# Packed constant transfers and a block compression with stationary token blocks, in an eight-core layer kernel

## The chip, the cores and the metric

The kernel runs as one program on the 8 cores of one Trainium2 chip (trn2). Each core has TensorE (PE; its weight loads are shown as PEld), VectorE (DVE), ScalarE (ACT), GpSimd (POOL) and SyncE (SP), and 16 DMA engines that its queues share. The metric is the device time of the slowest core in microseconds (us). Lower is better.

## The reference

One layer of a hybrid block over 256 tokens of width 2048. Three attention branches (differential, block-sparse, memory) read projections of x; their outputs go through up-projections with gates, an output projection and a norm; then a layer of 16384 experts, of which each token and head takes 16. The part that the change rewrites is the compression of the block-sparse branch, in which every block of 32 tokens (stride 16, so 15 blocks, 4 groups, keys and values apart) becomes one key and one value:

```python
def compress(raw, pe, w1, w2):
    blk = raw[:, :, cidx] + pe
    return jax.nn.gelu(blk.reshape(B, B_GROUPS, n_c, CMP_LEN * B_DH) @ w1) @ w2

k_cmp = compress(kv[0, 0], cmp_pe[0], cmp_w1[0], cmp_w2[0])
v_cmp = compress(kv[0, 1], cmp_pe[1], cmp_w1[1], cmp_w2[1])
```

So w1 is 2048 x 256 and w2 is 256 x 64, for keys and for values; there are 4 x 15 = 60 blocks of each.

## The kernel before, in words

Every core takes 32 of the 256 tokens. All weights come from DRAM as one stream of 176 slots of 1 MiB (128 rows of 8 KiB), in the order of the list STREAM, into a ring of 7 slots (RING). SP issues them (L343): slot n waits until PE has multiplied slot n - 7. A slot is light when only the core's own 32 tokens go through it (L610, L667, L712, L811, L953; four 32-column groups of the array work side by side), and heavy when it makes keys or values of all 256 tokens (L648, L651). A heavy slot passes ACT, which copies its high part (high, L388, in two halves), then POOL, which subtracts to get the low part (L360), then PE. The 28 heavy slots stand three or four light ones apart.

Ahead of the stream, SP issues x transposed in four quarters of its rows (x_t, 128 rows of 16 KiB, 4 KiB of each at a time, L337) and the core's own tokens (xq, L338). ACT issues thirteen other transfers before its first computation (L390 to L397): the bias table, one-hot rows, gate weights, the identity matrix, the memory (2 MiB in rows of 16 KiB) and eight constants, of which lambda and the subln weights are one DRAM row read 128 times. Four x_t semaphores, and one each for xq, the first four, the memory and the eight late ones, tell who may start. DVE writes a mask row into the table (L985).

The compression runs after heavy slot 24 (v 8). Its slots are cmp 0 to 3. With w1 stationary (128 x 128 pieces) and the 60 blocks moving (L801), PE makes the hidden rows transposed, 128 hidden x 60 blocks, keys and values side by side, in PSUM banks 6 and 7. The next light slots are wv_mem 0 to 3 (L811). In ACT's program, the GELU of the hidden rows (L515) stands behind high(25), the two copies of heavy slot v 9, which lies in the stream behind wv_mem 3. PE then waits for the GELU (s_hid) and multiplies with w2 (L825, L828) before it goes on to the heavy slot v 9, wv_mem 4 to 7, the scores against compressed keys (L835) and the transposes of the memory branch's output (L841, recorded at L625), which wait for an ACT copy that stands behind high(26).

After the stream, expert rows come by indirect DMA from two tables (L374) into a nest of twelve 1 MiB buffers (NEST), the same in both kernels: 32 gathers for the dot products (DVE, L1228), 32 for the mix (PE, L969).

Of the kernel before, what the change touches and what calls it, by code (L numbers as in the profile page):

```python
# [32 lines left out]
P = 128  # L33
T = 256
TT = T // P
ROWS = T // CORES
# [72 lines left out]

def rel_buckets():  # L110
# [8 lines left out]
def build(nc, x_t, xq_t, x_own, mem_t, stream, w_gate, tab, onehot, lam, subln, pe_cols, w2, keys_t,  # L119
          ln_params, identity, same_row, row_id, band_id, cmp_mask, iota16, u_tab, v_tab, out):  # L120
    ctx = ExitStack()
    with ctx:
# [55 lines left out]
        tab_sb = at(O_RAW + 1440, HEADS, BUCKETS + 1)  # L178
# [4 lines left out]
        hid_cmp = at(O_RAW, 2 * 2 * 64).rearrange("p (h k n) -> p h k n", h=2, k=2)  # L183

# [14 lines left out]
        xq = small(DC * ROWS).rearrange("p (c r) -> p c r", c=DC)  # L199
# [7 lines left out]
        ident, same = small(P), small(P)  # L207
        delta = small(ROWS)
        iota = small(TOPK)
        subln_sb = small(A_DV)  # L210
        pe_sb = small(32).rearrange("p (k l) -> p k l", k=2)
        cmask = small(2 * N_CMP).rearrange("p (k n) -> p k n", k=2)
        w2_sb = small(256).rearrange("p (k h n) -> p k h n", k=2, h=2)
# [19 lines left out]
        def scratch(n):  # L233
# [40 lines left out]
        s_xt = [sem(f"x_t_landed_{q}") for q in range(4)]  # L274
        s_xhi, s_xlo = sem("x_high_ready"), sem("x_low_ready")
        s_xq, s_first, s_const, s_mem, s_late = (sem(n) for n in (
            "own_x_t_landed", "first_constants_landed", "constants_landed", "memory_landed",
            "late_constants_landed"))
        s_fill, s_mask = sem("constants_filled"), sem("mask_bias_filled")
# [22 lines left out]
        s_pair, s_win, s_hid, s_w2, s_bd = (sem(n) for n in (  # L302
            "raw_paired", "windows_ready", "cmp_hidden_ready", "cmp_kv_ready", "cmp_kv_copied"))
# [29 lines left out]
        @block.sync  # L333
        def _(sp):
            for q in range(4):
                part = slice(q * 1024, (q + 1) * 1024)
                sp.dma_start(xt[:, part], x_t[:, part]).then_inc(s_xt[q], 16)  # L337
            sp.dma_start(xq, xq_t).then_inc(s_xq, 16)  # L338
            for n in range(SLOTS):
                if n >= RING:  # L340

                    sp.wait_ge(s_used, n - RING + 1)
                sp.dma_start(ring[n % RING], stream[n]).then_inc(s_ring[n % RING], 16)  # L343
            sp.wait_ge(s_norm, 2)
            sp.dma_start(out, final).then_inc(s_out, 16)
            sp.wait_ge(s_out, 16)
# [31 lines left out]
        def _(act):  # L378
# [38 lines left out]
            for q in range(4):  # L417
                part = slice(q * 1024, (q + 1) * 1024)
                act.wait_ge(s_xt[q], 16)
# [179 lines left out]
        def _(pe):  # L599
# [58 lines left out]
            pe.wait_ge(s_xq, 16)  # L658
            for n in range(12):
                for name, i in LIGHT_1[n]:  # L660
# [9 lines left out]
                    if (name, i) == ("q_mem", 7):  # L670

                        pe.wait_ge(s_first, 4 * 16)
                        pe.wait_ge(s_mask, 1)
# [116 lines left out]
            for i in range(6):  # L790
                if i in HEAVY_4:
                    heavy(*HEAVY_4[i])
                for name, k in LIGHT_4[i]:
                    if name == "cmp":
                        kv = k // 2
                        pe.wait_ge(s_utc, 4)
                        pe.wait_ge(s_win, 2 * B_GROUPS)
                        w = landed(name, k).rearrange("p (l n) -> p l n", l=8)
                        for l in range(8):
                            for h in range(2):  # L800
                                last = pe.matmul(ps[:, 6 + h, 64 * kv:64 * kv + 60], w[:, l, h * P:(h + 1) * P],  # L801
                                                 windows[:, kv, 8 * (k % 2) + l, :], start=k % 2 + l == 0,
                                                 stop=k % 2 == 1 and l == 7)
                        last.then_inc(s_used, 1)
                    elif name == "wv_mem":
                        if k == 0:
                            pe.wait_ge(s_gsig[1], 1)
                        w = landed(name, k).rearrange("p (c n) -> p c n", c=2)
# [112 lines left out]
            pe.wait_ge(s_const, 8 * 16)  # L921
# [53 lines left out]
        def _(dve):  # L975
# [9 lines left out]
            dve.memset(tab_sb[BUCKETS:BUCKETS + 1, :], NEG).then_inc(s_mask, 1)  # L985


# [7 lines left out]
            dve.wait_ge(s_const, 8 * 16)  # L995
# [339 lines left out]
```

## Time and profile before

| | us |
|---|---|
| median of 3 runs | 793.68 |
| lowest, highest | 792.96, 795.58 |
| the profiled execution: device time | 791.09 |
| the profiled execution: span of its slowest core (core 2) | 789.3 |
| the profiled execution: spans of all cores | 782.9 to 789.3 |

The rows further down come from the profiled execution, times from the start of its core's span; its device time is 1.8 us over its span. The profile has a page (busy time, the span in 40 slices, DMA queues, the chain that ended last, costly groups, DMA issues), and a trace that answers finer questions: stretches of time, the timeline, DMA queues of a stretch, waits. A percentage of a queue is the time that its packets took, over 16 engines and the stretch.

### The profile page before, as it was taken

Reading aid. Unit: us, or ns where it says so; the run is one execution under the profiler, and the core shown is the slowest. Engines: PE = TensorE matmul, PEld = TensorE weight load, DVE = VectorE, ACT = ScalarE, POOL = GpSimd, SP = SyncE. Lnnn points to the kernel's source line nnn. Section 1 sums busy time; section 2 is a strip of 40 time slices with the busy share of each in tenths; the row PEclk is TensorE's granted clock in tenths of the full one; section 3 lists DMA queues with packets and bytes.
Section 4 is the critical chain, followed back from the end, with each engine's and each line's share of the span. In section 5 each row is a group of like instructions: output and inputs, shape, how many; then the busy total and the mean of one; then the engine's idle time right before and its main releaser. Section 6 shows DMA issues by size and latency. Waiting matters only on the chain.

```text
span 789.3 us, 7613 instructions; the slowest of 8 cores (782.9 to 789.3 us)
## 1 busy us (share of the span) xinstructions
PE 490.2 (62%) x3339; PEld 265.8 (34%) x3339; DVE 160.5 (20%) x274; ACT 112.7 (14%) x185; POOL 223.3 (28%) x127
## 2 busy tenths in 40 slices
PE   0268787987977987977969577566550000165664
PEld 0057565766754744545845211002210000000000
DVE  0210100010001061200322000001219997600001
ACT  0121312122212123111413101001001000000000
POOL 0042424244524222422222000000053887332300
PEclk9998889999999998988989756555755555555555
DMA  8999999999999999999999999999999999999995
GB/s 250 271 331 335 338 320 335 325 348 333 296 341 344 346 342 318 350 344 344 333 331 344 345 339 324 336 353 340 337 333 334 343 341 335 331 343 341 339 335 207
DMA packets 38305, 259.99 MB, mean 329 GB/s; under 512 B 4799, under 2 KB 6268, under 8 KB 7292
## 3 DMA queue, kind: packets, MB, share of 16 engines
q1 hardware_dynamic: 26208, 187.18, 70.7%
q0 software_dynamic: 9216, 67.11, 24.8%
q10 hardware_dynamic: 2848, 5.21, 2.2%
q8 instruction: 26, 0.43, 0.2%
q14 instruction: 7, 0.06, 0.0%
HBM read 259.20 MB, written 0.29 MB: 329 GB/s over the span
## 4 chain that ended last, share of the span: by engine, by line
DMA 59%; PE 26%; POOL 8%; ACT 2%; DVE 2%; issue 2%; SPq 0%; POOLq 0%; DVEq 0%; ACTq 0%
DMA raw_ring<-in_stream 42%; DMA main<-in_v_tab,work 9%; PE ps L651 7%; PE ps L648 6%; PE ps L610 5%; DMA work<-in_v_tab,work 4%; POOL low_ring L360 4%; DMA main<-in_u_tab,work 4%; POOL raw_ring L374 2%; PE ps L801 2%; ACT high_weights L388 2%; POOL main L374 2%; PE ps L953 1%; PE ps L730 1%; PE ps L625 1%
## 5 line engine op out<-in xcount | busy, mean ns | idle before, releaser
L360 POOL TENSOR_TENSOR low_ring<-raw_ring,high_weights 128x1024 fp32r<-128x1024 f32 x56 | 131.5, 2368 | 286.5 <-ACT high_weights L388 286.5
L610 PE MATMUL ps<-raw_ring,main 128*32 128x512 f32 x832 | 127.9, 721 | 39.2 <-DMA raw_ring<-in_stream 38.0
L651 PE MATMUL ps<-split_x,high_weights 128*128 128x256 f32 x512 | 107.9, 312 | 40.0 <-POOL low_ring L360 40.0
L651 PEld LDWEIGHTS ps<-split_x,high_weights 128*128 128x128 f32 x512 | 91.6, 219 | 53.5 <-issue 49.6
L969 PE MATMUL ps<-raw_ring,main 128*32 128x512 f32 x144 | 33.0, 1007 | 117.0 <-DVE main L1232 96.3
L388 ACT ACTIVATE high_weights<-raw_ring 128x1024 fp32r<-128x1024 f32 x56 | 56.5, 1050 | 278.4 <-DMA raw_ring<-in_stream 260.1
L651 PE MATMUL ps<-split_x,low_ring 128*128 128x256 f32 x256 | 79.0, 309 | 0.0
L648 PE MATMUL ps<-high_weights,split_x 128*128 128x512 f32 x192 | 61.7, 449 | 23.2 <-POOL low_ring L360 23.2
L374 POOL DMA_INDIRECT main<-in_u_tab,work x9 | 16.6, 1848 | 172.5 <-DVE work L1212 157.0
L610 PEld LDWEIGHTS ps<-raw_ring,main 128*32 128x32 f32 x832 | 21.8, 118 | 114.2 <-DMA raw_ring<-in_stream 80.1
L651 PEld LDWEIGHTS ps<-split_x,low_ring 128*128 128x128 f32 x256 | 56.0, 219 | 0.0
L648 PEld LDWEIGHTS ps<-high_weights,split_x 128*128 128x128 f32 x192 | 41.1, 219 | 38.7 <-POOL low_ring L360 14.9
L969 PEld LDWEIGHTS ps<-raw_ring,main 128*32 128x32 f32 x144 | 3.5, 136 | 145.2 <-DVE main L1232 96.8
L388 ACT ACTIVATE main<-ps 128x256 f32<-128x256 f32 (+5 forms) x63 | 24.6, 419 | 122.2 <-PE ps L625 38.2
L1228 DVE CUSTOM_DVE_ANT_0 main<-raw_ring,main 128x2048 f32<-128x2048 f32 x17 | 39.0, 2292 | 4.9 <-DMA raw_ring<-in_u_tab,work 3.0
L953 PE MATMUL ps<-raw_ring,main 128*32 128x256 f32 x256 | 24.6, 534 | 18.1 <-DMA raw_ring<-in_stream 18.1
L648 PE MATMUL ps<-low_ring,split_x 128*128 128x512 f32 x96 | 33.2, 431 | 0.0
L374 POOL DMA_INDIRECT raw_ring<-in_v_tab,work x18 | 22.9, 1273 | 30.8 <-PE ps L969 23.2
L1154 DVE SCALAR_TENSOR_TENSOR main<-main,ps 128x512 f32<-128x512 f32 x2 | 1.4, 686 | 143.3 <-PE ps L969 95.0
L374 POOL DMA_INDIRECT raw_ring<-in_u_tab,work x17 | 28.0, 1645 | 5.2 <-issue 4.9
L667 PE MATMUL ps<-raw_ring,main 128*32 128x256 f32 x128 | 9.7, 445 | 28.1 <-DMA raw_ring<-in_stream 28.1
L969 PE MATMUL ps<-main 128*32 128x512 f32 x72 | 17.3, 1053 | 8.5 <-DMA main<-in_v_tab,work 8.5
(175 smaller groups left out, 374.9 us busy)
## 6 DMA issues: line engine op xcount, KB each, us to landing
raw_ring<-in_stream SPq DMA_DIRECT2D x176, 1024.0 KB, 16.3
work<-in_x_t SPq DMA_DIRECT2D x4, 512.0 KB, 8.7
main<-in_mem_t ACTq DMA_DIRECT2D x1, 2048.0 KB, 21.0
main<-in_keys_t ACTq DMA_DIRECT2D x1, 1024.0 KB
main<-bias_rows ACTq DMA_DIRECT2D x4, 192.0 KB, 17.9
main<-in_w_gate ACTq DMA_DIRECT2D x1, 384.0 KB
raw_ring<-in_v_tab,work POOLq DMA_INDIRECT x18, 35.1
raw_ring<-in_u_tab,work POOLq DMA_INDIRECT x17, 25.7
```

The lines of the kernel that those rows point to most:

```text
L360: pool.tensor_tensor(ring_lo[slot][:, part], ring[slot][:, part], w_hi[:, part].bitcast(F32), ALU.subtract).then_inc(s_split, 1)
L374: pool.indirect_dma_start(nest[m % NEST], None, table, bass.IndirectOffsetOnAxis(ap=pick_u[:, m % PICKS:m % PICKS + 1], axis=0)).then_inc( ...
L388: return act.activation(dst, src, ACT.Copy, **kw)
L610: last = pe.matmul(ps[ROWS * j:ROWS * (j + 1), bank, :], rows_t, w[:, BAND * j:BAND * (j + 1)], start=first, stop=final)
L625: last = pe.transpose(ps[:, bank, s * P:(s + 1) * P], src[:, s * P:(s + 1) * P], ident)
L648: last = pe.matmul(ps[:, 2 + t, :], x[:, 4 * (i % 4) + c, t * P:(t + 1) * P], w[:, c, :], start=first and i % 4 + c == 0, stop=final and i ...
L651: last = pe.matmul(ps[:, 2 + at_n % 2, 0:T], w[:, c, :], x[:, c, :], start=first and c == 0, stop=final and c == DC - 1)
L667: last = pe.matmul(ps[ROWS * j:ROWS * (j + 1), 4, 0:M_DH], xq[:, 2 * i + c, :], w[:, c, M_DH * j:M_DH * (j + 1)], start=i + c == 0, stop=i ...
L801: last = pe.matmul(ps[:, 6 + h, 64 * kv:64 * kv + 60], w[:, l, h * P:(h + 1) * P], windows[:, kv, 8 * (k % 2) + l, :], start=k % 2 + l == ...
L953: last = pe.matmul(ps[ROWS * j:ROWS * (j + 1), 1 + h, 0:T], rows_of[:, c % 4, c // 4, :], w[:, k, T * j:T * (j + 1)], start=c == 0, stop=c ...
L969: last = pe.matmul(ps[ROWS * j:ROWS * (j + 1), 0, :], spread[:, m, :], nest[g % NEST][:, BAND * j:BAND * (j + 1)], start=m == 0, stop=m == ...
L1228: dve.tensor_tensor_reduce(dot_out, nest[m % NEST], x_rep, 1.0, 0.0, ALU.mult, ALU.add, hidden[:, m:m + 1]).then_inc(s_dot, 1)
```

## The change

Five things are edited.

- x_t is loaded in two halves (8 KiB of each row) in place of four quarters. ACT still splits it in quarters.
- Nine tensors (xq, identity, same, delta, iota, subln, pe, w2, cmask) become columns of one DRAM tensor, packed, 128 rows of 1262 floats (5048 bytes), one transfer from SP behind x_t. What was a repeated DRAM row is written out 128 times on the host.
- The gate weights and lambda become gate_lam (128 rows of 4 KiB), the one-hot rows, the table and its mask row become onehot_tab (33 rows of 1248 bytes). ACT issues these two and the memory: three in place of thirteen. DVE's write of the mask row goes.
- The compression's first layer has the 60 blocks stationary and w1 moving: the hidden rows lie 60 blocks x 256 hidden, keys in PSUM partitions 0 to 59 and values in 64 to 123. cmp slots are packed anew, so that each has four taps of keys and of values.
- GELU now writes rows, so four transposes on PE and one ACT copy bring them to the old form. The transposes stand ahead of wv_mem 2, behind a wait for the GELU; the copy stands between nsa_exp(0) and nsa_exp(1).

```diff
-            for q in range(4):
-                part = slice(q * 1024, (q + 1) * 1024)
+            for q in range(2):
+                part = slice(q * 2048, (q + 1) * 2048)
                 sp.dma_start(xt[:, part], x_t[:, part]).then_inc(s_xt[q], 16)
-            sp.dma_start(xq, xq_t).then_inc(s_xq, 16)
+            sp.dma_start(packed_sb, packed).then_inc(s_pack, 16)
...
-            act.dma_start(tab_sb[0:BUCKETS, :], tab).then_inc(s_first, 16)
-            for dst, src in ((onehot_sb, onehot), (wgate_sb, w_gate), (ident, identity)):
-                act.dma_start(dst, src).then_inc(s_first, 16)
+            act.dma_start(at(O_RAW, 1024), gate_lam).then_inc(s_gatelam, 16)
+            act.dma_start(at(O_RAW + 1152, BIAS_W + HEADS, BUCKETS + 1), onehot_tab).then_inc(s_table, 16)
             act.dma_start(memt, mem_t).then_inc(s_mem, 16)
-            for dst, src in ((lam_in, lam.to_broadcast([P, 256])), (subln_sb, subln.to_broadcast([P, A_DV])),
-                             (pe_sb, pe_cols), (cmask, cmp_mask), (w2_sb, w2), (same, same_row), (delta, row_id),
-                             (iota, iota16)):
-                act.dma_start(dst, src).then_inc(s_const, 16)
...
             act.wait_ge(s_used, used_by("cmp", 3))
-            for h in range(2):
-                last = act.activation(hid_cmp[:, h, :, 0:60],
-                                      ps[:, 6 + h, 0:P].rearrange("p (k n) -> p k n", k=2)[:, :, 0:60],
-                                      ACT.Gelu_apprx_tanh)
-            last.then_inc(s_hid, 1)
+            for kv in range(2):
+                of = slice(64 * kv, 64 * kv + 60)
+                last = act.activation(hid_rows[of], ps[of, 6, 0:CMP_HIDDEN], ACT.Gelu_apprx_tanh)
+            last.then_inc(s_hrow, 1)
             nsa_exp(0)
+            act.wait_ge(s_hidt, 1)
+            copy(hid_cmp.rearrange("p h k n -> p k h n")[:, :, :, 0:60],
+                 ps[:, 6:8, 0:256].rearrange("p k (h n) -> p k h n", h=2)[:, :, :, 0:60]).then_inc(s_hid, 1)
             nsa_exp(1)
...
-                        w = landed(name, k).rearrange("p (l n) -> p l n", l=8)
-                        for l in range(8):
-                            for h in range(2):
-                                last = pe.matmul(ps[:, 6 + h, 64 * kv:64 * kv + 60], w[:, l, h * P:(h + 1) * P],
-                                                 windows[:, kv, 8 * (k % 2) + l, :], start=k % 2 + l == 0,
-                                                 stop=k % 2 == 1 and l == 7)
+                        w = landed(name, k).rearrange("p (v l n) -> p v l n", v=2, l=4)
+                        for l in range(4):
+                            for kv in range(2):
+                                last = pe.matmul(ps[64 * kv:64 * kv + 60, 6, 0:CMP_HIDDEN],
+                                                 windows[:, kv, 4 * k + l, :], w[:, kv, l, :], start=k + l == 0,
+                                                 stop=k == 3 and l == 3)
...
+                        if k == 2:
+                            pe.wait_ge(s_hrow, 1)
+                            for h in range(2):
+                                for kv in range(2):
+                                    of = slice(64 * kv, 64 * kv + 60)
+                                    last = pe.transpose(ps[:, 6 + kv, P * h:P * h + 60],
+                                                        hid_rows[of, h * P:(h + 1) * P], ident[of, of])
+                            last.then_inc(s_hidt, 1)
```

ACT's queue at the start of the program, before. An in_ name is a DRAM input, the sizes are partitions x elements of 4 bytes. The thirteenth transfer, iota, and then the computations stand behind these.

```order
L390 DMA main<-in_tab 32x24
L392 DMA main<-in_onehot 33x288
L392 DMA main<-in_w_gate 128x768
L392 DMA main<-in_identity 128x128
L393 DMA main<-in_mem_t 128x4096
L397 DMA main<-in_lam 128x256
L397 DMA main<-in_subln 128x128
L397 DMA main<-in_pe_cols 128x32
L397 DMA main<-in_cmp_mask 128x30
L397 DMA main<-in_w 128x256
L397 DMA main<-in_same_row 128x128
L397 DMA main<-in_row_id 128x32
```

The same place now; the rows behind the transfers are ACT's first computations, and L401 on are lines of the changed kernel.

```order
L401 DMA main<-in_gate_lam 128x1024
L402 DMA main<-in_onehot_tab 33x312
L403 DMA main<-in_mem_t 128x4096
L399 ACT_TABLE_LOAD
L399 ACTIVATE split_x<-work 128x1024 x4
L399 ACTIVATE high_weights<-raw_ring 128x1024 x4
```

Three transfers stand where thirteen stood, and the memory is third in place of fifth. Next, PE at the compression, before: L801 is the first layer, L779 the scores of two groups, L811 the slots wv_mem 0 to 3, L825 and L828 the second layer, L648 the heavy slot v 9.

```order
L801 MATMUL ps<-main,raw_ring 128x60 x64
L779 MATMUL ps<-main 128x256 x4
L811 MATMUL ps<-raw_ring,main 32x256 x32
L825 MATMUL ps<-main 64x60 x2
L828 MATMUL ps<-main 15x64 x8
L648 MATMUL ps<-high_weights,split_x 128x512 x4
```

PE at the same place now: L808 is the first layer, L820 the transposes of the hidden rows, L826 the wv_mem slots.

```order
L808 MATMUL ps<-raw_ring,main 60x256 x32
L787 MATMUL ps<-main 128x256 x4
L826 MATMUL ps<-raw_ring,main 32x256 x16
L820 MATMUL ps<-main 128x60 x4
L826 MATMUL ps<-raw_ring,main 32x256 x16
L840 MATMUL ps<-main 64x60 x2
L843 MATMUL ps<-main 15x64 x8
L656 MATMUL ps<-high_weights,split_x 128x512 x4
```

The wait for the GELU stood behind four wv_mem slots and now stands behind two, with a second wait (for the copy) where the first one was. ACT at the same place, before; the first row is the high part of v 9, L492 are exponentials.

```order
L388 ACTIVATE high_weights<-raw_ring 128x1024 x2
L515 ACT_TABLE_LOAD
L515 ACTIVATE main<-ps 128x2x60 x2
L492 ACT_TABLE_LOAD
L492 ACTIVATE main<-main 128x256 x4
```

And ACT there now:

```order
L399 ACTIVATE high_weights<-raw_ring 128x1024 x2
L522 ACT_TABLE_LOAD
L522 ACTIVATE main<-ps 60x256 x2
L498 ACT_TABLE_LOAD
L498 ACTIVATE main<-main 128x256 x2
L399 ACTIVATE main<-ps 128x2x2x60
L498 ACTIVATE main<-main 128x256 x2
```

The GELU keeps its place behind the high part of v 9, and the copy of the transposed rows has come in between the exponentials.

## Rows read from the trace of the kernel before

**Rows 1.** The page: 40 slices of the span, DMA share and GB/s.

```profile
DMA  8999999999999999999999999999999999999995
GB/s 250 271 331 335 338 320 335 325 348 333 296 341 344 346 342 318 350 344 344 333 331 344 345 339 324 336 353 340 337 333 334 343 341 335 331 343 341 339 335 207
```

**Rows 2.** The page: chain that ended last, by engine.

```profile
DMA 59%; PE 26%; POOL 8%; ACT 2%; DVE 2%; issue 2%; SPq 0%; POOLq 0%; DVEq 0%; ACTq 0%
```

**Rows 3.** Chain in order of time, 0 to 66 us: start, us, what.

```profile
3.56 23.11 DMA raw_ring<-in_stream
...
28.79 24.16 DMA raw_ring<-in_stream
```

**Rows 4.** Stretches: from:to, engines busy, PEclk, DMA share, GB/s.

```profile
0.00:5.00 5.00, 0.00 (x0) 0.00 (x0) 0.08 (x1) 0.00 (x0) 0.69 (x7) 1.00 0.60 132
5.00:10.00 5.00, 0.00 (x0) 0.00 (x0) 0.00 (x0) 0.00 (x0) 0.00 (x0) 1.00 0.96 259
10.00:20.00 10.00, 0.00 (x0) 0.00 (x0) 0.00 (x0) 2.24 (x2) 0.00 (x0) 1.00 1.00 303
20.00:25.00 5.00, 0.00 (x0) 0.00 (x0) 4.63 (x4) 2.94 (x4) 0.00 (x0) 1.00 0.91 234
25.00:45.00 20.00, 7.53 (x48) 3.23 (x49) 0.00 (x0) 2.00 (x2) 4.21 (x2) 1.00 0.97 294
60.00:560.00 500.00, 393.03 (x2763) 238.86 (x2766) 57.55 (x120) 95.38 (x160) 122.18 (x52) 0.84 0.99 336
200.00:205.00 5.00, 5.00 (x44) 2.83 (x43) 0.00 (x0) 1.33 (x2) 4.28 (x2) 1.00 0.66 202
```

**Rows 5.** DMA queues of 20 to 45 us: packets, MB, share of 16 engines.

```profile
q1 hardware_dynamic: 882, 6.46, 85.5%
q10 hardware_dynamic: 871, 0.59, 10.1%
```

**Rows 6.** DMA of 0 to 45 us: core 2, then core 3.

```profile
DMA packets 2995, 12.03 MB, mean 267 GB/s; under 512 B 643, under 2 KB 1286, under 8 KB 2054
...
DMA packets 3378, 13.42 MB, mean 298 GB/s; under 512 B 830, under 2 KB 1503, under 8 KB 2271
```

**Rows 7.** Spans of two cores, and clocks.

```profile
core 2: 789.3 us, clock 0.761
core 3: 782.9 us, clock 0.758
```

**Rows 8.** Timeline, ACT's last early transfer: start, us, engine, line.

```profile
9.11 8.61 ACTq L397 DMA_DIRECT2D main<-in_iota  x1
```

**Rows 9.** Groups by form: busy, mean ns; lines L801, L730.

```profile
L801 PE MATMUL ps<-main,raw_ring 128*128 128x60 f32 x128 | 14.4, 274 | 0.0
L730 PE MATMUL ps<-main 128*128 128x256 f32 x32 | 7.2, 382 | 0.0
```

**Rows 10.** Timeline from 386 us: start, us, line, form [idle before, releaser].

```profile
386.10 3.66 PE L811 MATMUL ps<-raw_ring,main 128*32 128x256 f32 x64
386.25 2.00 ACT L388 ACTIVATE high_weights<-raw_ring 128x1024 fp32r<-128x1024 f32 x2 [24.46 <-DMA raw_ring<-in_stream]
...
389.56 0.43 ACT L515 ACTIVATE main<-ps 128x120 f32<-128x120 f32 x2
...
391.41 1.20 PE L648 MATMUL ps<-high_weights,split_x 128*128 128x512 f32 x4
...
400.06 1.07 PE L811 MATMUL ps<-raw_ring,main 128*32 128x256 f32 x16 [0.19 <-DMA raw_ring<-in_stream]
...
404.68 2.00 ACT L388 ACTIVATE high_weights<-raw_ring 128x1024 fp32r<-128x1024 f32 x2 [10.01 <-DMA raw_ring<-in_stream]
...
407.09 0.66 PE L625 MATMUL ps<-main 128*128 128x128 f32 x2 [5.41 <-ACT main L388]
```

**Rows 11.** Chain in order of time: two heavy value slots, start, us, what.

```profile
272.67 5.46 PE ps L648 x24
...
362.93 7.94 PE ps L648 x24
```

More of the change, by code:

```diff
@@ L107 @@
 O_MISC = O_BIAS + QUADS * T
+PACKED_WIDTHS = {"xq": DC * ROWS, "identity": P, "same": P, "delta": ROWS, "iota": TOPK, "subln": A_DV, "pe": 32,
+                 "w2": 256, "cmask": 2 * N_CMP}
+PACKED = sum(PACKED_WIDTHS.values())
 def rel_buckets():
@@ L116, in rel_buckets, with build @@
     return np.where(n < half, n, np.minimum(large, BUCKETS - 1))
-def build(nc, x_t, xq_t, x_own, mem_t, stream, w_gate, tab, onehot, lam, subln, pe_cols, w2, keys_t,
-          ln_params, identity, same_row, row_id, band_id, cmp_mask, iota16, u_tab, v_tab, out):
+def build(nc, x_t, packed, x_own, mem_t, stream, gate_lam, onehot_tab, keys_t, ln_params, band_id, u_tab, v_tab, out):
     ctx = ExitStack()
@@ L197, in small, with from_pack @@
             return at(off, n, height)
-        xq = small(DC * ROWS).rearrange("p (c r) -> p c r", c=DC)
+        packed_sb = small(PACKED)
+        inside = [0]
+        def from_pack(n):
+            first = inside[0]
+            inside[0] += PACKED_WIDTHS[n]
+            return packed_sb[:, first:inside[0]]
+        xq = from_pack("xq").rearrange("p (c r) -> p c r", c=DC)
+        ident, same, delta, iota, subln_sb = (from_pack(n) for n in ("identity", "same", "delta", "iota", "subln"))
+        pe_sb = from_pack("pe").rearrange("p (k l) -> p k l", k=2)
+        w2_sb = from_pack("w2").rearrange("p (k h n) -> p k h n", k=2, h=2)
+        cmask = from_pack("cmask").rearrange("p (k n) -> p k n", k=2)
         qt_mem = small(T).rearrange("p (s r) -> p s r", s=2)
@@ L206, in build @@
         o_t = small(24 * ROWS).rearrange("p (c r) -> p c r", c=24)
[L207 to L213, printed above, removed]
         k_cmp = small(2 * 16).rearrange("p (g n) -> p g n", g=2)
@@ L1271 @@
                              row_chunks(w_in[:, av][:, 0:512]), row_chunks(w_in[:, av][:, 512:1024])]),
-        "cmp": np.concatenate([row_chunks(a["cmp_w1"][0, k]) for k in range(2)]),
+        "cmp": a["cmp_w1"][0].reshape(2, 4, 4, P, CMP_HIDDEN).transpose(1, 3, 0, 2, 4).reshape(4, P, HW),
         "wv_mem": row_chunks(mem_kv[:, 1024:2048]),
@@ L1316 @@
         own = x[tokens]
+        pieces = {**constants, "xq": rows_to_parts(own.T),
+                  "cmask": np.broadcast_to(mask, (BANDS, ROWS, 2, N_CMP))}
+        masked = np.full((1, HEADS), NEG, np.float32)
         m = {
-            "xq_t": rows_to_parts(own.T), "x_own": own.reshape(ROWS, BANDS, BAND).transpose(1, 0, 2).reshape(P, BAND),
-            "onehot": onehot, "cmp_mask": np.broadcast_to(mask, (BANDS, ROWS, 2, N_CMP)).reshape(P, 2, N_CMP),
+            "packed": np.concatenate([pieces[n].reshape(P, w) for n, w in PACKED_WIDTHS.items()], axis=1),
+            "x_own": own.reshape(ROWS, BANDS, BAND).transpose(1, 0, 2).reshape(P, BAND),
+            "onehot_tab": np.concatenate([onehot, np.concatenate([a["rel_bias"], masked])], axis=1),
         }
         maps.append({**shared, **{k: np.ascontiguousarray(val) for k, val in m.items()}})
-    names = ["x_t", "xq_t", "x_own", "mem_t", "stream", "w_gate", "tab", "onehot", "lam", "subln", "pe_cols",
-             "w2", "keys_t", "ln_params", "identity", "same_row", "row_id", "band_id", "cmp_mask", "iota16", "u_tab",
-             "v_tab"]
+    names = ["x_t", "packed", "x_own", "mem_t", "stream", "gate_lam", "onehot_tab", "keys_t", "ln_params", "band_id",
+             "u_tab", "v_tab"]
     nc = bacc.Bacc("TRN2", target_bir_lowering=False, num_devices=CORES)
```

48 lines of the change are left out of this document (26 added, 22 removed).

## The prediction, made before the run

> **What bounds the kernel now.** I read the slices of the span first. The DMA share stands at 9 tenths or more in all slices but the first and the last, and the rate lies at 320 to 350 GB/s nearly everywhere [rows 1]. So the question is always what the transfers lose, and not which engine is busy. The chain that ended last agrees: 59% of it is DMA, 26% PE [rows 2]. Then I looked for places where the rate is low. There are two kinds. In 200 to 205 us the share is 0.66 and the rate 202 GB/s: PE has two heavy slots in a row there and hands slots back late, so the queue runs dry [rows 4]. The other place is the head. The first two slices hold 250 and 271 GB/s [rows 1]. Cut finer, the head moves 132, 259, 303, 234 and 294 GB/s in its five stretches up to 45 us, against 336 over the 500 us from 60 on, although the DMA share is 0.91 or more in all but the first [rows 4]. The packets take long; the engines have work. The chain in time says that this counts: the first link is a DMA of 23.11 us that ends at 26.7, and the next but one again a DMA, of 24.16 us [rows 3]. Nothing later wins time back, since the rest runs at the rate of the memory. The cores bear it out: by 45 us core 3 has moved 13.42 MB and core 2 12.03 MB [rows 6], which at 336 GB/s is 4.1 us, and their spans are 6.4 us apart in the same direction [rows 7].
>
> **The size of the loss.** Core 2's 12.03 MB would take 35.8 us at 336 GB/s. They took 45, so 9.2 us are lost. About 1.7 us of this is the time before any byte flows (an estimate: the first slices of the finer DMA view are empty, and 132 GB/s over 5 us is 0.66 MB, 2.0 us at full rate), which no packing changes. That leaves 7.5 us on core 2. On core 3, 13.42 MB are 39.9 us, so 5.1 - 1.7 = 3.4 us are left. The change can win at most 7.5 us on the slowest core, and some 3.4 us if another core is then the slowest.
>
> **Part 1, the packed constants.** The bytes stay (SP's packed tensor is 646 KB against 262 KB for xq, and ACT's queue is lighter by as much). Twelve transfers fewer are issued, 6 in place of 18, and the small packets go. In 20 to 45 us the ACT queue moved 0.59 MB in 871 packets and took 10.1% of the engines, which is 2.5 us; at 336 GB/s the bytes take 1.8 us. That alone wins 0.8 us. In the same stretch 4.4% of the engines' time, 1.1 us, belongs to no packet, and the stream's 6.46 MB took 85.5%, 21.4 us, against 19.2 us at 336, so 2.2 us are slow packets of the stream itself [rows 5]. Whether these are slow because of the small reads beside them (128 reads of one DRAM row for lambda and for subln among them) no row tells: from 0, if it is the common start of eight cores, to 2.2, if it is the small reads. I take half, 1.1, since the stretch with the worst rate, 20 to 25, has the constants in it and the stretch ahead, with the memory's long rows, is faster (303) [rows 4]. The idle share I take at two thirds, 0.7. Together 2.6 us, from 0.8 to 4.1.
>
> **Part 2, x_t in halves and the order of the head.** In 5 to 10 us the rate is 259 GB/s, in 10 to 20 303 [rows 4]; against 336 that is 1.1 and 1.0 us, and 1.3 us in the first 5 us behind the start. In this stretch x_t comes in 4 KiB pieces; now in 8 KiB pieces, with the memory's 16 KiB rows beside it from the beginning. I take a third of the 3.4 us, 1.1 us, with 0 and 3.4 as ends. The issue side is free: SP issues one transfer fewer ahead of the stream, and ACT no longer sits 8.61 us in its last one [rows 8], which only moves its x split, whose result PE needs at 40 us. Its cover is the wait for slot 3, the first heavy one. Waits on packed, on gate_lam and on the table come earlier than what they replace.
>
> On x_t a page of the skill speaks against the change. The Trainium skill, DMA: Bandwidth & Descriptors, section "Latency and other measured facts", says that rows whose pitch in DRAM is a large power of two are read slowly and that padding the pitch cures it. x_t keeps its pitch of 16 KiB, so by that rule part 2 would win nothing; the page's own pitches begin at 512 KiB, and no run here separates it yet. The same page's cost table puts a fixed cost of some 2.0 us on a transfer; twelve fewer would be an estimate of 24 us by that page, which the trace refuses as a sum, since all of the head's loss is 7.5 us [rows 4, 6].
>
> **Part 3, the compression.** Before, 128 passes of 60 columns took 14.4 us, up to 385 us [rows 9]. Now there are 64 passes of 256 columns; one such pass takes 7.2/32 = 0.22 us where nothing runs beside it [rows 9], so 14.3 us without overlap, and 7.2 us if keys and values, which lie in different halves of the array's columns, run side by side. The light slots with four column groups do that. I take 7.2 to 9. So PE is done at 378 rather than 385. This wins nothing at the end. The gain goes into a new wait: PE does the scores (1.1 us) and wv_mem 0 and 1 (1.9 us) by about 381 and then stands ahead of wv_mem 2 for the GELU. ACT has that behind the high part of v 9, which landed at 386.25; 2.0 us of copies, the table load up to 389.56 and the GELU (0.43 us, now perhaps 0.9) put it at 390.4 [rows 10]. PE idles 9 us. Then come the transposes (0.6), wv_mem 2 and 3 (1.9), while ACT does its table load, two exponentials and the copy, until 392.9; the second layer takes 1.4, and v 9 starts at 394.4 in place of 391.41, 3.0 us late. Next late are wv_mem 4 to 7, the compressed scores, and the transposes at 407.09. Ahead of those PE stood 5.41 us for an ACT copy behind the high part of v 10, landed at 404.68 [rows 10]. That wait takes up the 3.0 us; 2.4 are left. The slots: v 10 was issued at the end of wv_mem 0 to 3's slots and is issued some 3 us later now, with transfers ahead of it until 400.06 [rows 10], so the queue stays fed. Cost 0; bounded by -1 (PE may hand back four cmp slots earlier) and +3.
>
> **Sum.** 2.6 + 1.1 + 0 = 3.7 us on core 2. Since the loss of other cores is less than half as large, the slowest core of a run wins less than core 2 would; I take 3.2. Profiled execution 791.1 - 3.2 = 787.9. The median before is 2.6 us above the profiled execution, so the median after is 793.7 - 3.2 = 790.5.
>
> **The rivals.** A measurement of this kernel can tell about 0.3%, 2.4 us.
> *The head keeps its loss.* The stream packets are slow because eight cores start at once, and x_t because of its layout; only the 0.8 us and a bit of idle time go. For it: 5 to 10 us is slow with hardly any small packets. Against it: 20 to 25 is slower than 10 to 20. Win 0.8 to 1.5: 792.6.
> *The head recovers in full.* Long rows everywhere, no repeated row. Win 6 to 7.5 on the slowest core: 787.2.
> *The new wait starves the queue.* PE holds wv_mem 2 for 9 us, and its clock falls while it idles (the granted clock is 1.00 in 370 to 385 but falls after idle stretches, mean 0.84 [rows 4]); a heavy value slot takes 7.94 us after idle time and 5.46 in a busy stretch [rows 11], so v 9 takes 2.5 us more, its slot comes back at 403.5, with one or two transfers left ahead of it. If these are done before, a gap as in 200 to 205 us opens: 5 x (336 - 202)/336 = 2.0 us [rows 4]. It decides from the point where PE is over 5.4 us late at 407; every us beyond that delays all later slots as well. At 9 us late it costs 2.0 + 3.6 = 5.6 us and turns the win of 3.2 into a loss: 796.1.
>
> **Chances.** Forecast (win 2 to 5) 0.50, loss kept 0.27, full recovery 0.14, starved 0.09. Of the forecast a sixth lies under 2.4 us. Faster by over 0.3%: 0.42 + 0.14 = 0.56, and a little for a lucky draw, 0.58. Within: 0.34. Slower: 0.08. The range runs from near the full recovery, 787.0, to 794.5, which takes in the kept loss with the spread of the runs.
>
> **What would show it.** In the profile after, bytes by 45 us on the slowest core near 13 MB; 20 to 25 us at 300 GB/s or more; the first slot landed at 23 to 25 us (26.8 before) [rows 3]; the first layer in 7 to 9 us; PE idle some 9 us ahead of the transposes; DMA share 0.99 through 370 to 410. Wrong if 5 to 25 us stays at 230 to 300 GB/s (rival one), or if the share falls below 0.95 around 400 us (rival three).

## The result, and the profile after

| | before | after |
|---|---|---|
| median of 20 runs each, us | 793.89 | 790.88 |
| lowest, highest | 791.22, 804.06 | 788.95, 794.57 |
| the profiled execution: device time | 791.09 | 790.71 |
| its slowest core's span | 789.3 (core 2) | 788.9 (core 4) |

The ratio is 0.997, with a 95% interval of 0.9957 to 0.9983. The medians are over all executions and lie 3.0 us apart; the ratio compares fast executions alone, without the few that fell in a slower state of the chip, and gives 2.4 us (1.3 to 3.4). The two profiled executions lie only 0.4 us apart, so they show where time went, not how much the change is worth. The mean of the eight spans, which depends less on one core, is 786.9 before and 785.4 after.

The page of the changed kernel: DMA share and GB/s of 40 slices, the packets of all queues, and the chain that ended last by engine.

```profile
DMA  8999999998999999999989999999999999999995
GB/s 263 342 341 338 329 324 336 338 341 298 303 342 343 340 339 332 333 345 341 338 294 333 341 342 347 321 343 346 343 330 331 339 346 342 327 344 336 344 336 193
DMA packets 36673, 259.99 MB, mean 330 GB/s; under 512 B 4063, under 2 KB 4892, under 8 KB 5404
...
DMA 56%; PE 25%; POOL 11%; ACT 3%; issue 2%; DVE 2%; SPq 0%; POOLq 0%; DVEq 0%; ACTq 0%
```

Against [rows 1] the second slice rises from 271 to 342 GB/s: the head is better. New is the 294 in the 21st slice, around 400 us (before 331), where the compression is. Cut finer, on the slowest core (4): from:to, engines busy, PEclk, DMA share, GB/s.

```profile
0.00:5.00 5.00, 0.00 (x0) 0.00 (x0) 0.00 (x0) 1.28 (x1) 0.69 (x7) 1.00 0.61 138
5.00:10.00 5.00, 0.00 (x0) 0.00 (x0) 0.00 (x0) 0.19 (x1) 0.00 (x0) 1.00 0.94 283
10.00:20.00 10.00, 0.00 (x0) 0.00 (x0) 2.36 (x2) 2.74 (x3) 0.00 (x0) 1.00 0.99 315
20.00:25.00 5.00, 0.12 (x4) 0.15 (x8) 2.79 (x7) 1.07 (x2) 0.00 (x0) 1.00 0.99 339
25.00:45.00 20.00, 12.92 (x82) 8.59 (x82) 0.00 (x0) 2.00 (x2) 4.67 (x2) 1.00 1.00 344
60.00:560.00 500.00, 380.89 (x2639) 222.57 (x2639) 51.51 (x120) 95.98 (x162) 122.07 (x52) 0.83 0.99 333
195.00:200.00 5.00, 5.00 (x43) 2.83 (x43) 0.00 (x0) 1.33 (x2) 3.39 (x2) 1.00 0.65 187
...
390.00:395.00 5.00, 5.00 (x52) 2.68 (x51) 1.89 (x8) 3.31 (x10) 1.27 (x1) 0.56 0.97 333
395.00:400.00 5.00, 5.00 (x27) 4.09 (x25) 0.00 (x0) 1.87 (x9) 0.00 (x0) 1.00 0.94 375
400.00:405.00 5.00, 5.00 (x77) 2.96 (x75) 0.00 (x0) 1.93 (x3) 4.40 (x2) 1.00 0.59 151
```

From 20 us on the head now runs at the rate of the rest: 339 and 344 GB/s where [rows 4] had 234 and 294. The old gap of 200 to 205 us has moved to 195 to 200 with the same size (share 0.65), since everything is earlier. The last row is a gap that was not there: 0.59 and 151 GB/s.

The queues of 20 to 45 us on core 4, which answer to [rows 5], and the sum of 0 to 45 us on the cores with the fewest and the most bytes, 1 and 7, which answer to [rows 6]:

```profile
q1 hardware_dynamic: 1192, 8.58, 100.1%
q10 hardware_dynamic: 1, 0.00, 0.0%
```

```profile
DMA packets 1906, 13.79 MB, mean 306 GB/s; under 512 B 210, under 2 KB 243, under 8 KB 499
...
DMA packets 1955, 14.12 MB, mean 314 GB/s; under 512 B 218, under 2 KB 251, under 8 KB 507
```

No idle time, no small packet, and the stream has moved 8.58 MB in place of 6.46. The cores lie between 13.8 and 14.1 MB where they lay between 12.0 and 13.4. The mean of eight rises from 12.92 to 13.94 MB, 1.02 MB or 3.0 us at 336 GB/s; the slowest core's figure from 12.03 to 13.84, 5.4 us. Split in time, the means of eight go from 0.66 to 0.82 MB in the first 5 us, from 4.58 to 4.54 in 5 to 20 us, and from 7.67 to 8.57 in 20 to 45 us. So nearly the whole gain lies behind 20 us.

The compression, by groups (busy, mean ns of one | idle before, releaser): the first layer and the transposes.

```profile
L808 PE MATMUL ps<-raw_ring,main 128*60 128x256 f32 x64 | 7.1, 380 | 0.0
L820 PE MATMUL ps<-main 60*128 60x60 f32 x4 | 0.5, 335 | 9.9 <-ACT main L522 9.9
```

And the timeline of PE and ACT there on core 4, against [rows 10] (start, us, engine, line, form [idle before, releaser]):

```profile
369.66 7.12 PE L808 MATMUL ps<-raw_ring,main 128*60 128x256 f32 x64
...
377.78 1.93 PE L826 MATMUL ps<-raw_ring,main 128*32 128x256 f32 x32
...
385.48 2.00 ACT L399 ACTIVATE high_weights<-raw_ring 128x1024 fp32r<-128x1024 f32 x2 [25.24 <-DMA raw_ring<-in_stream]
...
388.80 0.77 ACT L522 ACTIVATE main<-ps 60x256 f32<-60x256 f32 x2
...
389.62 0.47 PE L820 MATMUL ps<-main 60*128 60x60 f32 x4 [9.90 <-ACT main L522]
...
390.02 3.64 PE L826 MATMUL ps<-raw_ring,main 128*32 128x256 f32 x32
...
393.59 0.68 PE L840 MATMUL ps<-main 128*64 128x60 f32 x4
...
395.25 0.96 PE L656 MATMUL ps<-high_weights,split_x 128*128 128x512 f32 x3
...
400.92 3.66 PE L826 MATMUL ps<-raw_ring,main 128*32 128x256 f32 x64
...
405.17 0.41 PE L633 MATMUL ps<-main 128*128 128x128 f32 x2
```

The first layer takes 7.1 us in place of 14.4, PE then stands 9.90 us for the GELU, and wv_mem 2 and 3 behind it take 3.64 us where wv_mem 0 and 1, the same work, took 1.93. The granted clock is 0.50 up to 394 us and 0.56 over the stretch of 390 to 395. The heavy slot v 9 starts 9.8 us after ACT began its copies (395.25 - 385.48); before, 5.2 us (391.41 - 386.25). It is handed back at 400.9. The DMA engines run dry just before: their share is 0.72 in 399 to 400 us, then 0.14 and 0.02 in the next two. At 405.17 the wait of 5.41 us is gone: what it could take up it took up, but the queue had already been empty. The chain that ended last shows the same. Before, it ran through a transfer of the stream from 388.96 to 404.65 us; on core 4 now it runs through ACT and PE there (the row of 395.32 is v 9):

```profile
385.48 2.00 ACT high_weights L399 x2
...
390.09 3.57 PE ps L826 x32
...
395.32 5.67 PE ps L656 x24
400.99 3.59 PE ps L826 x64
```

A late v 9 alone doesn't make a gap. On cores 2, 6 and 7 it starts 9.3 to 9.7 us after its copies too, and they have none near 400. So how far the queue is ahead at that point must matter too, which is argued here and not shown.

How much is idle: I added, for each core, the idle part of every microsecond from 46 to 770 us in which over a fifth of the engines' time was idle. Before, the eight cores have 0.0 to 1.9 us, mean 0.8, and nothing near 400. After, 0.3 to 4.7, mean 2.1, and the slowest cores (4, 0 and 3) have 4.7, 4.0 and 3.4. So the head gives a core 3.0 us on average and 1.3 go back; 1.7 is near the 1.5 between the mean spans. Of the 1.3, some 1.0 lies between 395 and 403 us (gaps on cores 0, 1, 3, 4 and 5), the rest mainly at 193 to 198 us, where the old gap is. Between the slowest cores the account is worse: 5.4 us from the head less 2.8 of idle time leave 2.6, and the spans are 0.4 us apart. In 60 to 560 us core 4 ran at 333 GB/s where core 2 had 336, which is 4.5 us with the idle time in it; why the rest is slower, no run shows.

### The profile page after: what moved, and what is told of

The parts are those of the page before. It is cut to its first block, busy times and chain, and to the rows that moved or that the text cites. A ratio compares the mean times of both kernels' runs of the same rounds, so it can differ in the third digit from the quotient of the medians.

```text
span 788.9 us, 7481 instructions; the slowest of 8 cores (781.7 to 788.9 us)
## 1 busy us (share of the span) xinstructions
PE 485.8 (62%) x3279; PEld 254.2 (32%) x3279; DVE 151.5 (19%) x273; ACT 113.7 (14%) x186; POOL 239.0 (30%) x127
## 4 chain that ended last, share of the span: by engine, by line
DMA 56%; PE 25%; POOL 11%; ACT 3%; issue 2%; DVE 2%; SPq 0%; POOLq 0%; DVEq 0%; ACTq 0%
DMA raw_ring<-in_stream 43%; DMA main<-in_v_tab,work 9%; PE ps L659 7%; PE ps L656 7%; DMA work<-in_v_tab,work 4%; POOL raw_ring L385 4%; PE ps L618 4%; POOL low_ring L371 4%; POOL main L385 3%; ACT high_weights L399 2%; POOL work L385 1%; PE ps L826 1%; PE ps L738 1%; PE ps L967 1%; PE ps L983 1%
## 5 line engine op out<-in xcount | busy, mean ns | idle before, releaser
L656 PE MATMUL ps<-high_weights,split_x 128*128 128x512 f32 x192 | 59.8, 438 | 25.3 <-POOL low_ring L371 25.3
L399 ACT ACTIVATE main<-ps 128x256 f32<-128x256 f32 (+4 forms) x64 | 24.9, 419 | 120.3 <-PE ps L633 37.8
L385 POOL DMA_INDIRECT raw_ring<-in_v_tab,work x18 | 28.0, 1556 | 25.2 <-PE ps L983 23.1
L967 PE MATMUL ps<-raw_ring,main 128*32 128x256 f32 x256 | 25.3, 543 | 14.3 <-DMA raw_ring<-in_stream 14.3
```

Source lines behind the costliest of these rows:

```text
L385: pool.indirect_dma_start(nest[m % NEST], None, table, bass.IndirectOffsetOnAxis(ap=pick_u[:, m % PICKS:m % PICKS + 1], axis=0)).then_inc( ...
L399: return act.activation(dst, src, ACT.Copy, **kw)
L656: last = pe.matmul(ps[:, 2 + t, :], x[:, 4 * (i % 4) + c, t * P:(t + 1) * P], w[:, c, :], start=first and i % 4 + c == 0, stop=final and i ...
L967: last = pe.matmul(ps[ROWS * j:ROWS * (j + 1), 1 + h, 0:T], rows_of[:, c % 4, c // 4, :], w[:, k, T * j:T * (j + 1)], start=c == 0, stop=c ...
```

## The experiments

Kernels stand beside runs of the kernel before on the same chip, whose median is given with the first of each group. Four of them come as a group, then four, three and one.

**The packing without the new compression.** The changed kernel with the old first layer, GELU and slots:

```diff
-                            for kv in range(2):
-                                last = pe.matmul(ps[64 * kv:64 * kv + 60, 6, 0:CMP_HIDDEN],
-                                                 windows[:, kv, 4 * k + l, :], w[:, kv, l, :], start=k + l == 0,
+                            for h in range(2):
+                                last = pe.matmul(ps[:, 6 + h, 64 * kv:64 * kv + 60], w[:, l, h * P:(h + 1) * P],
+                                                 windows[:, kv, 8 * (k % 2) + l, :], start=k % 2 + l == 0,
```

> The changed kernel with the compression as it was before: transfers packed, first layer with w1 stationary. Theory G (the head wins about 5 us, and the wait for the GELU ahead of wv_mem 2 gives back about 2 in a gap of the DMA near 400 us): 788.5 us, ratio to before 0.993, bytes by 45 us 13.8 MB, no gap in 395 to 405 us. Rival H (the head wins only the 3 us that were measured, and the compression costs nothing at the end): 790.9, ratio 0.996 to 0.997, as with both parts.

Measured: 785.71 us beside 789.48, ratio 0.9966 (0.9929 to 1.0003). The head's bytes are those of the changed kernel, 13.9 to 14.1 MB by 45 us on all cores. The packing carries the win, though this interval alone just reaches no change: four of its twelve executions took 792 to 796 us and the other eight 785 to 789. The forecast of 0.993 (theory G) missed by the ratio. On the six cores whose clock stayed up in this stretch (see the end of the document) there is no gap near 400 us, but gaps elsewhere, mostly at 192 to 198 and 322 to 328, add up to 1.0 to 6.8 us of idle time. The medians put this kernel 1.6 us under the one with x_t in quarters below, which is the changed kernel but for the quarters.

**The new compression without the packing.** The same edit the other way, in the kernel before.

> The kernel before with the new compression alone. Theory G: slower than before by 1 to 2.5 us, ratio 1.001 to 1.003, with a DMA share below 0.9 in 395 to 405 us on some cores. Rival H: ratio 1.000, no gap.

Measured: 790.44 us, ratio 1.0013 (0.9988 to 1.0037), with 12.1 to 13.4 MB by 45 us as before. Four of its cores have a gap between 393 and 403 us; their idle time by the sum above is 1.8 to 3.4 us. So the gap belongs to part 3 and needs no faster head. Its price, 1.0 us, is inside the interval.

**GELU ahead of the heavy slot's copies.** In ACT's program of the changed kernel:

```diff
-            high(25)
-
             act.wait_ge(s_used, used_by("cmp", 3))
...
             nsa_exp(1)
+            high(25)
```

> The changed kernel with the two copies of heavy slot v 9 moved, in ScalarE's program, from ahead of the GELU to behind the second pair of exponentials. Theory G: PE waits under 2 us ahead of the transposes in place of 9.9, the gap near 400 us closes, 788.5 us, ratio to before 0.993. Rival H: the wait was covered, the time stays at 790.9, ratio 0.996 to 0.997.

Measured: 785.72 us, ratio 0.9953 (0.9929 to 0.9977). On its core 4:

```profile
371.98 0.77 ACT L520 ACTIVATE main<-ps 60x256 f32<-60x256 f32 x2 [15.10 <-PE ps L807]
...
374.80 0.34 PE L819 MATMUL ps<-main 60*128 60x60 f32 x4
...
384.52 2.07 PE L655 MATMUL ps<-high_weights,split_x 128*128 128x512 f32 x4 [4.58 <-POOL low_ring L371]
```

```profile
395.00:400.00 5.00, 2.58 (x31) 1.62 (x24) 2.87 (x5) 2.76 (x5) 2.94 (x2) 0.95 1.02 351
400.00:405.00 5.00, 5.00 (x17) 3.98 (x16) 2.75 (x6) 0.04 (x1) 1.73 (x1) 0.71 0.98 328
```

The GELU runs 17 us earlier, PE doesn't stand for it, v 9 starts 3.5 us after its copies began (384.52 - 380.99) and waits for its own low part alone, and no core has a gap between 380 and 410 us. The new wait, through the late v 9, is what makes the gap. The ratio forecast (0.993) missed here too, and the idle time as a whole didn't fall: the sum used above gives a mean of 2.6 us, as gaps at 192 to 198 us and at the stream's end have grown.

**x_t in quarters again**, in the changed kernel:

```diff
-            for q in range(2):
-                part = slice(q * 2048, (q + 1) * 2048)
+            for q in range(4):
+                part = slice(q * 1024, (q + 1) * 1024)
                 sp.dma_start(xt[:, part], x_t[:, part]).then_inc(s_xt[q], 16)
```

> The changed kernel with x_t loaded in four quarters again. If the halves win what the prediction gave them (1.1 us), 792.0 and 283 GB/s in 5 to 10 us falls to about 260. If rows of 4 KiB cost nothing against rows of 8 KiB, 790.9 and the same rate.

Measured: 787.31 us, ratio 0.9969 (0.9946 to 0.9992), 13.6 to 14.2 MB by 45 us. The quarters move as many bytes as the halves.

**The changed kernel once more**, unedited, beside the next three on another chip.

> The changed kernel itself, beside the others of this group, since the first group had none. Theory G: ratio to before 0.997, 1.5 to 2.5 us over the kernel with the GELU ahead of the copies of v 9. Rival H: no difference between the two.

Measured: 787.15 us beside 789.36, ratio 0.997 (0.9949 to 0.9991), the first result again.

**The early GELU once more**, on that chip.

> The kernel with the GELU ahead of the copies of v 9, timed beside the changed kernel. Theory G: ratio to before 0.995, lower than the changed kernel by 1.5 to 2.5 us. Rival H: the same as the changed kernel.

Measured: 786.32 us, ratio 0.9963 (0.9949 to 0.9976). It lies 0.8 us under the changed kernel by the medians, where 1.5 to 2.5 were forecast, and the intervals overlap. Part of what it wins is lost again in a gap at 568 to 574 us, at the stream's end, which several cores have now; the mean idle time is 2.1 us, and 2.2 in the changed kernel beside it.

**The transposes behind wv_mem 3.** PE multiplies all four wv_mem slots and only then waits for the GELU, so that it holds no landed slot:

```diff
-                        if k == 2:
-                            pe.wait_ge(s_hrow, 1)
...
                 if i == 1:
+                    pe.wait_ge(s_hrow, 1)
...
                     pe.wait_ge(s_hid, 1)
```

> The changed kernel with PE's wait for the GELU and the transposes moved from ahead of wv_mem 2 to behind wv_mem 3. If the gap comes from the two slots that PE holds back during the wait, the slots go back 9 us earlier, PE waits 1 to 3 us and the gap near 400 us is gone: as gelu_first, 2 us below the changed kernel. If it comes from v 9 starting 3 us late, half of the gap stays: PE still waits for the exponentials and the copy ahead of the second layer, 1 us below the changed kernel.

Measured: 788.07 us, ratio 0.9978 (0.9953 to 1.0003). It is no better than the changed kernel, and the gap is larger. Its core 7, the timeline and the stretches:

```profile
387.60 0.47 PE L834 MATMUL ps<-main 60*128 60x60 f32 x4 [4.67 <-ACT main L522]
...
391.01 1.89 PE L842 MATMUL ps<-main 128*15 128x64 f32 x16
...
392.83 2.07 PE L656 MATMUL ps<-high_weights,split_x 128*128 128x512 f32 x4
```

```profile
390.00:395.00 5.00, 4.60 (x25) 3.91 (x26) 1.88 (x8) 2.67 (x13) 0.00 (x0) 0.50 1.00 334
395.00:400.00 5.00, 5.00 (x20) 3.84 (x19) 0.00 (x0) 1.06 (x1) 0.00 (x0) 0.87 0.50 206
```

PE had handed back every wv_mem slot by 383, yet the engines run dry from 396 on. So the slots that PE holds during its wait are not the cause; v 9 is. It starts 9.4 us after its copies began (383.46), as late as in the changed kernel, and its first half runs at a granted clock of 0.50. My own expectation of this run, that slots handed back earlier would close the gap, fell here.

**Heavy slots apart.** The early GELU, and the heavy slot k_nsa 3 moved two light slots earlier, in the stream and in PE's program. At its old place the heavy slot k_nsa 4 follows it directly, so there the heavy slots don't stand three or four light ones apart:

```diff
-    STREAM += LIGHT_1[_i] + [KEYS_1[_i]]
+    STREAM += LIGHT_1[_i] + [KEYS_1[_i]] if _i < 11 else [LIGHT_1[_i][0], KEYS_1[_i]] + LIGHT_1[_i][1:]
```

> The kernel with the GELU ahead of the copies of v 9, and in stream and program the heavy slot k_nsa 3 moved two light slots earlier (behind q 14), so that it no longer stands right ahead of k_nsa 4. Five of eight cores had a DMA gap of 1 to 3 us in 192 to 197 us. If gaps of single cores count at the end, it closes and the time falls 1 to 2 us below gelu_first, to a ratio of 0.993. If the other cores' transfers use the time, it stays at 0.995.

Measured: 787.02 us, ratio 0.9963 (0.9949 to 0.9977): nothing over the early GELU. On core 4 the old gap is closed, and another has opened at the stream's end:

```profile
195.00:200.00 5.00, 4.69 (x39) 4.72 (x40) 0.00 (x0) 0.00 (x0) 2.52 (x2) 1.00 0.98 349
...
568.00:573.00 5.00, 2.80 (x26) 1.00 (x30) 3.28 (x10) 0.00 (x0) 1.09 (x1) 0.50 0.71 247
```

Other cores have theirs at 272 to 278 or 320 to 325 us, and cores 1 and 2 still at 193 to 197. A core that is ahead of the memory is stopped at the next weak place.

**Lambda and subln written out.** The kernel before with one thing changed: these two transfers read 128 different rows with the same contents, where they read one row 128 times.

```diff
-            for dst, src in ((lam_in, lam.to_broadcast([P, 256])), (subln_sb, subln.to_broadcast([P, A_DV])),
+            for dst, src in ((lam_in, lam), (subln_sb, subln),
```

> The kernel before, with lambda and subln written out 128 times in DRAM in place of one row read 128 times. If the repeated reads slow the stream beside them: 20 to 25 us rises from 234 to over 300 GB/s on most cores, 13.2 MB or more by 45 us on the slowest, ratio 0.998. If not: as before, 12.0 to 13.4 MB, ratio 1.000.

Measured: 788.45 us beside 790.95, ratio 0.9977 (0.9963 to 0.9991), 1.8 us by the ratio and 2.5 by the medians. The number, sizes and order of all transfers are as before. 20 to 25 us on cores 2 and 4:

```profile
20.00:25.00 5.00, 0.00 (x0) 0.03 (x1) 3.75 (x4) 1.93 (x3) 0.00 (x0) 1.00 1.00 329
...
20.00:25.00 5.00, 1.60 (x16) 0.69 (x16) 1.76 (x2) 0.00 (x0) 0.00 (x0) 1.00 0.99 350
```

All eight cores show 327 to 372 GB/s there; in the kernel before seven show 222 to 236. The cores' mean by 45 us is 13.63 MB, so 0.73 of the 1.02 MB of the whole change.

**The eight late constants later.** The kernel before, with these transfers issued behind the first heavy slot's copies (34 to 40 us) rather than from 3.6 us on:

```diff
-            for dst, src in ((lam_in, lam.to_broadcast([P, 256])), (subln_sb, subln.to_broadcast([P, A_DV])),
...
             high(0)
+            for dst, src in ((lam_in, lam.to_broadcast([P, 256])), (subln_sb, subln.to_broadcast([P, A_DV])),
```

> The kernel before, with the eight late constants issued behind ScalarE's first two copies of heavy slot 0 (some 40 us in) in place of at the start. If these small transfers cause the low rate: 20 to 45 us runs at 335 GB/s or more (282 before) and the 20 us behind the issue, 42 to 62, lose what the head gains, about 1 to 3 us; time the same. If the low rate is the common start of eight cores: 20 to 25 us stays at 230 GB/s and 42 to 62 at 335.

Measured: 791.23 us, ratio 1.0001 (0.9987 to 1.0016). Nothing is won, since the slow stretch goes with the transfers. All eight cores show 334 to 362 GB/s in 20 to 25 us, so a common start of eight cores is not what slows that stretch; 25 to 45 us runs at 290 to 318. Core 4, which is hit hardest; here part of the loss is idle time (share 0.80) and not slow packets:

```profile
25.00:35.00 10.00, 4.92 (x36) 0.97 (x28) 0.00 (x0) 1.00 (x2) 0.00 (x0) 1.00 1.00 338
35.00:45.00 10.00, 7.38 (x45) 7.41 (x46) 0.00 (x0) 1.00 (x2) 4.67 (x2) 1.00 0.80 243
```

**x_t in halves alone**, in the kernel before (the quarters' edit reversed).

> The kernel before with x_t in two halves. The prediction gave part 2, the halves and the new order together, 1.1 us. If the halves carry it: 5 to 10 us at 285 GB/s (259 before) and ratio 0.999. If the order does (the memory's 16 KiB rows beside x_t): as before.

Measured: 791.68 us, ratio 1.0012 (1.0 to 1.0025), 12.4 to 13.3 MB by 45 us. From both sides the halves win nothing.

**One repeated row put back.** The changed kernel, with lambda (1 KiB) again a transfer of its own that reads one row 128 times, behind the memory:

```diff
-            act.dma_start(at(O_RAW, 1024), gate_lam).then_inc(s_gatelam, 16)
+            act.dma_start(at(O_RAW, 768), gate_lam[:, 0:768]).then_inc(s_gatelam, 16)
...
+            act.dma_start(lam_in, gate_lam[0:1, 768:1024].to_broadcast([P, 256])).then_inc(s_gatelam, 16)
```

> The changed kernel, except that lambda is not in the transfer of the gate weights but comes as a transfer of its own behind the memory, 128 reads of the same DRAM row of 1 KiB. Theory (the repeated row slows the whole stream, 1 KiB of it is two thirds of what lambda and subln cost together): the ratio to the kernel before rises from about 0.997 to 0.999, 790 to 791 us beside a kernel before of 791 to 792 (1.5 to 2 us slower than the changed kernel); by 45 us the cores have 13.2 to 13.6 MB in place of 13.8 to 14.1, and one stretch of 5 us behind the memory shows 230 to 290 GB/s with a busy share over 0.9. Rival (the win of written rows came from the number of small transfers and their order, the repetition does nothing): the ratio stays at 0.996 to 0.997, 13.8 MB or more by 45 us, one transfer more costs nothing.

Measured: 787.55 us beside 789.1, ratio 0.9973 (0.9953 to 0.9994), and 14.0 to 14.3 MB by 45 us. Core 2:

```profile
20.00:25.00 5.00, 0.00 (x0) 0.00 (x0) 2.88 (x7) 1.31 (x2) 0.00 (x0) 1.00 1.03 354
25.00:45.00 20.00, 12.85 (x86) 8.56 (x87) 0.00 (x0) 2.00 (x2) 4.67 (x2) 1.00 1.00 344
```

The stream isn't slowed at all. My theory of the repeated row fell in this form: this one row read 128 times did no harm, with subln still written out. What is shown is that the slow stretch moves with the eight late constants, and that at their old place it goes when two of them are written out. What differs between the harmless and the harmful repetition is open: the subln row of 512 B, the place of two very small tensors in memory, or what the other small transfers do beside them. No run separates these.

## Why the prediction was right, and where it was wrong

The time (790.5 forecast, 790.88 measured), the sign and the range held. Two terms of the head were wrong in size, part 3 in its mechanism, and the errors nearly cancelled: that the median came within 0.4 us is luck. The profiled execution, forecast at 787.9, took 790.71, which is one draw out of 788.95 to 794.57.

**The bound** held. The kernel is limited by its transfers, head bytes turned into time at the rate of the memory, and halving a part of PE's work won nothing (compression alone: 1.0013).

**Part 1 was mis-sized.** It took 2.6 us, of which 1.1 was "half" of the 2.2 us of slow stream packets, and 0.7 two thirds of the idle time. In the changed kernel all of it went: 8.58 MB in 20 to 45 us, nothing idle, nothing slow. The split that no row could tell was told by writing out two tensors: 0.73 MB per core, 2.2 us at 336 GB/s, for those two alone. The right value was the upper end, 4.1 us, on a core like 2. Of the two causes between which the prediction split the 2.2 us, the common start of eight cores is out, as 20 to 25 us runs at 334 GB/s or more once the constants come later.

**Part 2 failed.** "I take a third of the 3.4 us" had no row of its own behind it, and the halves are worth 0 (quarters in the changed kernel: 13.6 to 14.2 MB by 45 us; halves in the kernel before: ratio 1.0012). The new order of the head, the other half of this term, has no run of its own. The stretches of 5 to 10 and 10 to 20 us run at 283 and 315 GB/s, where [rows 4] had 259 and 303, 0.25 MB or 0.7 us more; but core 2 had one of the lowest rates there (302 to 346 GB/s on the eight cores in 10 to 20 us), and the mean of eight cores in 5 to 20 us stayed (4.58 and 4.54 MB). A slip beside it: SP issues two transfers fewer ahead of the stream (3 for 5), not one. The Trainium skill, DMA: Bandwidth & Descriptors, section "Latency and other measured facts", would have had the piece size win nothing as long as x_t keeps its pitch, and the two runs agree with that outcome; that the pitch is the reason, none shows.

**The head as a whole** came out at 5.4 us from slowest core to slowest core (3.0 us in the mean of eight), where 3.7 on core 2 and 3.2 for the run were forecast, so between the forecast and the rival of full recovery (6 to 7.5). The signs that were named came: 20 to 25 us at 339 GB/s, the first slot landed at 24.74 us. The second sign says little: the slot was issued 1.4 us earlier (2.12 for 3.56) and took 22.62 us for 23.11. This is the chain's row for it:

```profile
2.12 22.62 DMA raw_ring<-in_stream
```

**Part 3: the step "Cost 0" failed.** The pieces ahead of it held: the first layer 7.1 us, the wait 9.9 us, the GELU's end at 389.6 for 390.4. Wrong was the start of v 9, "394.4 ... 3.0 us late". It started 9.8 us after its copies began and not 8.2, so 4.6 us later than before, as wv_mem 2 and 3 were costed at 1.9 us, a figure from a busy PE, and took 3.64 after the wait. And wrong was the conclusion "so the queue stays fed": the 5.41 us of slack at 407 lie behind the point that mattered. The queue ran dry at 400, before PE came to the wait. The sign "DMA share 0.99 through 370 to 410" missed with 0.59 in 400 to 405 us, below the 0.95 that was named for rival three. So its mechanism was at work, on five of the eight cores, but at a price of about 1 us and not of 5.6. The measures of the price are 1.0 us in the kernel before (compression alone), 0.8 us under the changed kernel when the early GELU takes the gap away, and 1.6 us between packing alone and the changed kernel with quarters. All have the same sign, but none is clear of the noise, and the idle time as a whole doesn't fall when the gap near 400 us goes. So the gap and its cause are shown, and its price at the end is not shown apart from the noise.

**Is there a better version?** The early GELU is the one to take: 0.8 us under the changed kernel beside it, though that difference is not clear of noise. Its ratios to the kernel before, 0.9953 and 0.9963, both lie clear of 1.

## What to carry to other kernels

In a kernel that the memory limits, count the bytes that each core has moved by the end of the head: that figure gave the size of the win before and after, and the small transfers of the head were its largest part, through what they did to the large ones beside them and not through their own bytes. When a step gets faster ahead of something that another engine will deliver no earlier, the time becomes idle time of PE, and what follows must be costed at the clock after idling; move the delivering work (here the GELU) ahead instead. Whether slack absorbs a delay depends on where it lies: it must come before the moment at which the queue runs out of slots.

## What the runs showed of the hardware

**Two tiny repeated reads slowed the stream beside them.** lambda and subln are 192 KiB of 13 MB, and with them in place seven of eight cores ran at 222 to 236 GB/s for some 5 us; with both written out all eight ran at 327 to 372. Lambda alone, read as a repeated row of a larger tensor in the changed kernel, cost nothing (354 GB/s). What makes the difference is open.

**The clock after a wait.** Behind 9.9 us of idle time PE had a granted clock of 0.50, the 1.2 GHz level, up to 394 us, and the same 32 passes took 3.64 in place of 1.93 us.

**The clock of a busy PE.** In the profiled execution of the packing without the new compression, cores 4 and 5 spent 10 us more than the others in the old first layer, with PE busy throughout. The engines ran dry with it, and most of what these two spans (794 us) have over the others (780 to 787) lies here. The granted clock of core 4 was 0.81 in 362 to 368 us, where core 3 had 1.00, and then fell to 0.50 without any idle time of PE; why, no run shows. Core 4, then core 3 of the same execution, then a stretch of core 4 with its granted clock of 0.50 and a DMA share of 0.60:

```profile
363.90 24.95 PE L807 MATMUL ps<-main,raw_ring 128*128 128x60 f32 x128
```

```profile
362.62 14.39 PE L807 MATMUL ps<-main,raw_ring 128*128 128x60 f32 x128
```

```profile
370.00:380.00 10.00, 10.00 (x49) 10.00 (x48) 0.00 (x0) 0.00 (x0) 0.00 (x0) 0.50 0.60 210
```

**Two halves of the array at once.** The same products took 14.4 us as 128 passes of 60 columns and 7.1 us as 64 passes of 256 columns with keys and values in different columns of the array. The Trainium skill, TensorEngine Tiling (Array Packing), section "When to Use Tiling", names this pair, operands swapped and two column tiles, for a moving side of 64 or less, and the trace agrees. It won no time here: with the compression alone the ratio is 1.0013, although the chain that ended last before leads through the step (PE ps L801, 2% of the span).
